# RWKV core: the first pair's 32x32 blocks are inverted by VectorE, the other five pairs' by GpSimd

## What was changed

The substitution becomes a function of the engine that runs it. VectorE runs it for pair 0, after its masks of the first `lows` and of `front(0)` and ahead of its masks of the second pair's `lows`; GpSimd waits on the count of its steps and runs it for pairs 1 to 5. The operations and their order are the same.

```diff
+        def substitute(G, step):
+
+            a = Y[0:96, :].rearrange("p (r s) -> p r s", r=BASE)
+            at = YT[0:96, :].rearrange("p (r s) -> p r s", r=BASE)
+            step(G.memset(Y[0:96, 0:BASE * BASE:BASE + 1], 1.0))
+            for k in range(1, BASE - 1):
+                rows, shape = BASE - 1 - k, [96, BASE - 1 - k, k]
+                part = product[0:96, 0:rows * k].rearrange("p (r s) -> p r s", r=rows)
+                step(G.tensor_tensor(part, a[:, k + 1:, k:k + 1].to_broadcast(shape), a[:, k:k + 1, 0:k].to_broadcast(shape), ALU.mult))
+                step(G.tensor_tensor(a[:, k + 1:, 0:k], a[:, k + 1:, 0:k], part, ALU.add))
+            step(G.tensor_copy(at.rearrange("p r s -> p s r"), a))
...
             for j in range(BPAIRS):
-                pool.wait_ge(R["yl"], 16 * (j + 1))
-                step(G.memset(Y[0:96, 0:BASE * BASE:BASE + 1], 1.0))
-                for k in range(1, BASE - 1):
...
-                step(G.tensor_copy(at.rearrange("p r s -> p s r"), a))
+                if j:
+                    pool.wait_ge(R["yl"], 16 * (j + 1))
+                    substitute(G, step)
+                else:
+                    n_sub[0] += SUB_STEPS
+                    pool.wait_ge(R["sub"], n_sub[0])
...
             for n in range(5):
                 lows(0, n)
             front(0, None)
+            n_sub = [2]
+
+            def sub_step(ins):
+                n_sub[0] += 1
+                ins.then_inc(R["sub"], 1)
+                dve.wait_ge(R["sub"], n_sub[0])
+
+            dve.wait_ge(R["sub"], 2)
+            dve.wait_ge(R["yl"], 16)
+            substitute(V, sub_step)
             for j in range(BPAIRS):
```

More of the change, by code:

```diff
@@ L610, in _ @@
             step(G.memset(XT, 0.0))
-            a = Y[0:96, :].rearrange("p (r s) -> p r s", r=BASE)
-            at = YT[0:96, :].rearrange("p (r s) -> p r s", r=BASE)
             for j in range(BPAIRS):
-                pool.wait_ge(R["yl"], 16 * (j + 1))
-                step(G.memset(Y[0:96, 0:BASE * BASE:BASE + 1], 1.0))
-                for k in range(1, BASE - 1):
[L617 to L620, removed]
-                step(G.tensor_copy(at.rearrange("p r s -> p s r"), a))
+                if j:
[4 more added lines that the diff above has]
+                    pool.wait_ge(R["sub"], n_sub[0])
                 if j:
```

## What the kernel has to compute

```python
def wkv_scan(r, w, k, v, a, b, s0):
    def step(s, inp):
        r_t, w_t, k_t, v_t, a_t, b_t = inp
        sa = jnp.einsum('dbhvk,dbhk->dbhv', s, a_t)
        s = s * w_t[..., None, :] + sa[..., :, None] * b_t[..., None, :] + v_t[..., :, None] * k_t[..., None, :]
        return s, jnp.einsum('dbhvk,dbhk->dbhv', s, r_t)
```

## Baseline

| | before |
|---|---|
| median of 3 runs | 3143.8 us (3143.55 to 3147.36) |
| profiled execution, its own time | 3147.17 us |
| its span | 3145.1 us |
| PE busy | 2894.3 us (92%) |
| DVE busy | 1453.2 us (46%) |
| ACT busy | 674.2 us (21%) |
| POOL busy | 1269.2 us (40%) |

### Its profile

The page is one execution under the profiler, slowest core; times in us unless marked ns, Lnnn a source line. Parts: engine busy times, 40 slices in busy tenths (PEclk is TensorE's granted clock), DMA queues, the critical chain, the costliest instruction groups (busy, mean ns, idle before and its releaser), DMA issues.

```text
span 3145.1 us, 56010 instructions
## 1 busy us (share of the span) xinstructions
PE 2894.3 (92%) x23044; PEld 2368.9 (75%) x23044; DVE 1453.2 (46%) x1809; ACT 674.2 (21%) x995; POOL 1269.2 (40%) x861
## 2 busy tenths in 40 slices
PE   6799998899999568998998999999999999999996
PEld 0587886688787468887886888888888888888885
DVE  0676677444877524454327333333434343333336
ACT  0222222101222211221113212122221212121221
POOL 0343344434333264562343444444444444444442
PEclk7799998889999789999999999999999999999998
DMA  9675566531432434334431322222222222222222
GB/s 401 239 253 177 196 218 223 175 82 62 156 112 96 179 82 113 87 82 141 185 99 61 100 94 93 93 94 96 97 93 93 93 95 97 95 93 93 93 95 111
DMA packets 162269, 404.25 MB, mean 129 GB/s; under 512 B 72560, under 2 KB 74352, under 8 KB 155312
## 3 DMA queue, kind: packets, MB, share of 16 engines
q1 hardware_dynamic: 131472, 302.94, 29.0%
q10 hardware_dynamic: 30336, 96.64, 8.8%
q0 software_dynamic: 288, 2.10, 0.2%
HBM read 362.29 MB, written 39.34 MB: 128 GB/s over the span
## 4 chain that ended last, share of the span: by engine, by line
PE 61%; issue 2%; DVE 2%; DMA 0%; ACT 0%; POOL 0%; SPq 0%; DVEq 0%; ACTq 0%; POOLq 0%
PE bank L1068 17%; PE bank L1069 17%; PE bank L1067 17%; PE bank L788 6%; PE bank L804 2%; PE bank L876 1%; PE bank L864 1%; PE bank L952 1%; PE bank L950 1%; DVE buf L1938 0%; DVE buf L1939 0%; PE bank L812 0%; DMA buf<-scaled_keys 0%; DVE buf L1895 0%; PE bank L825 0%
## 5 line engine op out<-in xcount | busy, mean ns | idle before, releaser
L631 POOL TENSOR_TENSOR buf<-buf 128x1024 fp32r<-128x1024 f32 x288 | 696.9, 2420 | 985.5 <-ACT buf L1267 985.4
L1068 PE MATMUL bank<-buf 128*128 128x512 f32 x2304 | 911.2, 395 | 0.0
L1069 PE MATMUL bank<-buf 128*128 128x512 f32 x2304 | 907.4, 394 | 0.0
L1067 PE MATMUL bank<-buf 128*128 128x512 f32 x2304 | 900.7, 391 | 0.2 <-POOL buf L631 0.2
L1267 ACT CAST buf<-buf 128x1024 fp32r<-128x1024 f32 x288 | 302.7, 1051 | 1260.4 <-PE bank L1069 1258.9
L1067 PEld LDWEIGHTS bank<-buf 128*128 128x128 f32 x2304 | 433.1, 188 | 105.4 <-issue 1.4
L1068 PEld LDWEIGHTS bank<-buf 128*128 128x128 f32 x2304 | 432.4, 188 | 100.5 <-issue 0.5
L1069 PEld LDWEIGHTS bank<-buf 128*128 128x128 f32 x2304 | 432.5, 188 | 92.6
L655 PE MATMUL bank<-buf 128*128 128x512 f32 (+1 forms) x1168 | 430.8, 369 | 20.2 <-POOL buf L599 12.6
L656 PE MATMUL bank<-buf 128*128 128x512 f32 (+1 forms) x1168 | 422.8, 362 | 0.0
L657 PE MATMUL bank<-buf 128*128 128x512 f32 (+1 forms) x1168 | 417.3, 357 | 0.0
(11 more groups left out here) (221 smaller groups left out, 2313.0 us busy)
## 6 DMA issues: line engine op xcount, KB each, us to landing
buf<-stream SPq DMA_DIRECT2D x382, 512.0 KB, 3.5
buf<-adarows ACTq DMA_DIRECT2D x108, 512.0 KB, 4.9
buf<-ada SPq DMA_DIRECT2D x32, 1024.0 KB, 13.0
scaled_keys<-buf ACTq DMA_DIRECT2D x18, 768.0 KB, 5.8
buf<-scaled_keys SPq DMA_DIRECT2D x18, 768.0 KB, 7.0
buf<-adarows SPq DMA_DIRECT2D x20, 512.0 KB, 6.4
buf<-tokens SPq DMA_DIRECT2D x4, 1536.0 KB, 21.3
buf<-bias ACTq DMA_DIRECT2D x6, 1024.0 KB, 6.1
```

Of the source, the lines that this page charges most:

```text
L631: G.tensor_tensor(wl2[b % SPLIT2], raw2[b], wh2[b % SPLIT2].bitcast(F32), ALU.subtract).then_inc(split2, 1)
L1067: pe.matmul(bank[:, :], lh, rh, start=start, stop=False)
L1068: pe.matmul(bank[:, :], lh, rl, start=False, stop=False)
L1069: return pe.matmul(bank[:, :], ll, rh, start=False, stop=stop)
```

## On the chip

The kernel needs nearly the same time, 0.43% less.

| | before | after |
|---|---|---|
| median | 3147.36 us (5 runs, 3143.55 to 3149.88) | 3132.12 us (5 runs, 3127.95 to 3137.37) |
| ratio to before | | 0.9957, 95% interval 0.9942 to 0.9972 |
| profiled execution, its own time | 3147.17 us | 3137.37 us |
| its span | 3145.1 us | 3135.6 us |

The ratio is 13.5 us of 3147.36, the interval 8.8 to 18.3 us, and the two medians lie 15.2 us apart: the kernel is faster, by some 0.4%. The profiled execution of after is the slowest of its five.

What follows compares the result with a forecast made beforehand. The first pair's serial chain was taken as the bound, with VectorE's inversion at 23.3 us in all, ending 11.2 us earlier. Nearly all of that was expected at the end: 3132.7 us, range 3128 to 3138.

Steps and rivals of the forecast that it cites:

- What bounds the stretch: First pair's start: TensorE idles 28.03 us while diagonal blocks are fetched, inverted, stored and spread; inversion is the largest link.
- The price on VectorE: First pair's inversion: 8.9 us fixed, 10.5 us elements, 1.4 us memset and copy, 2.5 us waits, together 23.3 us.
- The masks behind it: Next pair's five masks on VectorE move behind the inversion, under 5 us, done before the spread blocks land.
- The second pair: GpSimd's start on the second pair's blocks, behind the first pair's scatter, moves forward with the rest.
- Carried to the end: From the first pair's inversion to the kernel's end: nearly all of the 11.2 us gained arrives.
- A colder clock or a later stage: After the inversion: a later stage or colder TensorE clock absorbs part, leaving a gain of 5 to 8 us.
- Slow small operations: The 60 steps on VectorE cost 1.584 us each, 95 us in all, kernel about 3205 us; slower given 0.03.
- the rival: VectorE's 60 inversion steps are as slow as three-element operations beside a busy GpSimd, 1.584 us each; slower given 0.03.

## Afterwards

### Why the prediction was right

The main cause: for its first pair of heads the core waits for one serial chain (the 32x32 diagonal blocks are fetched, inverted, stored and spread), and the inversion is its longest link. VectorE takes 22.9 us for it where GpSimd took 36.7 us. It starts 2.6 us later than GpSimd did, 0.5 us of which is a later arrival of that execution at the core. The first 64x64 inverse came 11.8 us sooner, and the kernel went from 3147.36 to 3132.12 us (ratio 0.9957, 0.9942 to 0.9972). With each multiply made twice on VectorE, which puts about 11 us back into that link and nothing anywhere else, it took 3143.3 us, and the ratio to before was 0.9998 (0.9987 to 1.0008). That number shows it.

- **What bounds the stretch.** The prediction said that TensorE has nothing to do until the first pair's blocks are inverted and spread. It held: the first inverse came 11.8 us sooner when the inversion ended 11.7 us sooner, both counted from the same grams, and 10.9 us later again with the multiplies made twice.
- **The price on VectorE.** It was put together from rows of other operations: 8.9 us for 60 fixed parts, 10.5 us for 9,920 elements, 1.4 us for memset and copy, 2.5 us of waits, 23.3 us in all. Measured were 19.7 us for the 60 operations, 1.1 us for memset and copy, and 2.1 us of gaps: 22.9 us. The fixed part was a little larger than taken (0.165 us, not 0.148), the slope a little smaller (1.00 ns an element, not 1.06), and the errors partly cancelled.
  The Trainium skill, page "VectorE: DVE Perf Modes", section "The TRN2 errata — SBUF-src ops pay a fixed extra latency per instruction", gives (N+151)/0.96 ns for an fp32 `tensor_tensor` add, as measured at 512 and 2048 elements. Carried down to 240 elements that is an estimate of 407 ns, and the trace has 404 for the add and for the multiply; for 30 elements 189, and the trace has 196 and 195.
- **The masks behind it.** The prediction said that the next pair's masks move behind the inversion and are done before the blocks land. They ended at 1109.58 us, the first inverse began at 1118.50 us, and TensorE's new wait of 6.99 us for them cost nothing.
- **The second pair.** The prediction said that GpSimd gets the second pair's blocks sooner by as much. It started on them at 1126.70 us, where it was 1138.12 us.
- **Carried to the end.** 11.2 us were forecast, nearly all of it at the end. The first inverse gained 11.8 us, the profiled execution 9.5 us of span, the ratio says 8.8 to 18.3 us. The 11.2 us lie inside; the middle of it, 13.5 us, is not explained by the traces beyond 11.8 us, and executions of one kernel differ by up to some 9 us (3127.95 to 3137.37 us for after).
  That the forecast of 3132.7 us came within 0.6 us of the median is in part luck: it was counted down from 3143.8 us, the median of three runs of before, which stands at 3147.36 us with five. The difference of the medians is 15.2 us, not 11.2.
- **A colder clock or a later stage.** The prediction left room for these to take a part of the gain. The granted clock was 0.97 before and 0.96 after between the first inverse and the output projection and 0.99 in both from there on. The first of these stretches was 1.6 us longer in the trace of after, the second 0.3 us.
- **Slow small operations.** The way to the other side was that VectorE's small operations cost 1.584 us, as those on three elements did on the mean, most of them beside a busy GpSimd. The 60 operations took from 0.195 us (30 elements) to 0.404 us (240 elements), with GpSimd idle throughout. The 1.584 us were a mean of two kinds: two of the six took 0.15 us with GpSimd idle, and four took 2.30 us. Each of the four started some 0.4 us behind the start of a two-input operation of GpSimd (a subtraction) and ended when it did, to within 0.05 us, as here (timeline of before):

```profile
789.49 2.67 POOL L599 TENSOR_TENSOR buf<-buf 128x1024 fp32r<-128x1024 f32 x1
789.88 2.30 DVE L1587 TENSOR_TENSOR buf<-buf 128x3 f32<-128x3 f32 x1
792.10 0.15 DVE L1588 TENSOR_TENSOR buf<-buf 128x1 f32<-128x1 f32 x1
```

By these rows the rival needed GpSimd to be at such an operation at the same time, and it was idle just then. Whether the 60 steps would be held up beside a busy GpSimd was not tried.
- **Engine or place.** With GpSimd back on the first pair, but started where VectorE starts, the kernel took 3145.99 us (ratio 1.0003, 0.9993 to 1.0013). The gain is the engine's speed, not the new order.
  The Trainium skill, page "GPSIMD Engine Reference", section "Performance versus the Vector engine", has GpSimd 1.96 times as slow as VectorE in an fp32 `tensor_tensor` add of 2048 elements. By the elements alone the multiply comes near it here: 1.8 ns against 1.0 ns. The whole link has only a factor of 1.6 (36.7 against 22.9 us): the fixed parts, which hardly differ, and the waits between steps make up about half of it, and the two together are only some 1.4 times as long on GpSimd (about 16 against 12 us).

### What to carry to other kernels

Where a pipeline starts with one long chain of dependent small operations, look for the engine that is idle during just that chain: the assignment that is right in the steady state need not be right for the first turn. Price it by a fixed part, a slope and a gap for each step, from rows of the same engine; and read the shortest and longest of a group beside its mean, since 1.584 us was here a mean of 0.15 and 2.30 us. Before shortening such a link further, look at what its store then runs into: with all 60 operations of the inversion left out, 21.7 us of work, only 8.9 us reached TensorE, since the store was issued 6.1 us late behind the loads of the next pair on the same queue and then took 6.8 us longer to land.

### What I had not expected of the hardware

Without the rounds, the store of the inverses (four transfers of 192 KB) took from issue to the first read back 11.4 us, right behind loads on the same queue (three of 768 KB, one of 384 KB); with the loads issued 16 us and more before it, it took 4.6 us. Whether the queue or the memory held it was not tried.
